# Handing a fused decoder kernel its input and memory rows also with the contraction dimension first

### Which function is being tuned?

```python
def rms_norm(x, g):
    y = x * lax.rsqrt(jnp.mean(x * x, axis=-1, keepdims=True) + EPS)
    return y * g

def memory_kv(mem, norm_g, w_kv):                     # mem (1, 256, 1024), w_kv (1024, 512)
    k, v = jnp.split(rms_norm(mem, norm_g) @ w_kv, 2, axis=-1)
    return k.reshape(B, M, 4, 64), v.reshape(B, M, 4, 64)

def mlstm_layer(x, norm_g, w_in, gate_bias, head_g, w_out, mem_k, mem_v, mq_g, mk_g):
    proj = rms_norm(x, norm_g) @ w_in                 # x (1, 256, 1024), w_in (1024, 2568)
    q, k, v, o, ifg, mq = jnp.split(proj, offs, axis=-1)
    ifg = ifg + gate_bias
    hm = mlstm_chunkwise(q, k, v, ifg[..., :4], ifg[..., 4:])
    hm = rms_norm(hm, head_g) * jax.nn.sigmoid(o)
    mo = memory_attention(mq, mem_k, mem_v, mq_g, mk_g)
    return x + jnp.concatenate([hm, mo], axis=-1) @ w_out

x = mlstm_layer(x, ...)                               # layer 0
x = x + swiglu(rms_norm(x, ffn_norm[0]), ...)         # dense, 3584 hidden
...                                                   # shared latent K/V, layer 1 attention
x = x + moe_ffn(rms_norm(x, ffn_norm[1]), ...)        # 8 experts, top 2
```

### What was edited?

The host hands over three more arrays: x and mem with the contraction dimension first, and all norm weights as 73 columns of 128. The kernel loads them beside the plain rows, which the residual and the sums of squares still read. The turns of x, mem and norm weights go, and with them GpSimd's thirteen transfers. The first loads come in another order, and on ScalarE and VectorE the work on the memory rows and on the memory query moves behind front_hi(5), front_lo(5) and the gate steps. GpSimd's list of norms and masks stays as it was.

```diff
+        memTs = carve(5632, KD, NMEM)
+        xTs = xn[:, :, :].rearrange("p a b -> p (a b)").rearrange("p (k s) -> p k s", k=KD)
...
 # SyncE
-            for t in range(NT):
-                sp.dma_start(xres[:, t], x_d[t * P:(t + 1) * P]).then_inc(S(f"x_in{t}"), 16)
+            def fill_xt(pair):
+                sp.dma_start(xTs[:, 2 * pair:2 * pair + 2, :], T["x_turned"][:, 2 * pair:2 * pair + 2, :]).then_inc(S(f"xt_in{pair}"), 16)
+            fill_xt(0)
             for part in range(2):
                 w0, view = FIRST[part], stream[0][1][:, 2 * part:2 * part + 2, :]
...
-            sp.wait_ge(S("x_in0"), 16)
-            for n in (1, 2):
-                fill_big(place[n], stream[n][1])
+            fill_xt(2)
+            fill_big(place[1], stream[1][1])
+            fill_xt(3)
+            fill_big(place[2], stream[2][1])
+            fill_big(place[3], stream[3][1])
+            for t in range(NT):
+                sp.dma_start(xres[:, t], x_d[t * P:(t + 1) * P]).then_inc(S(f"x_in{t}"), 16)
+            fill_big(place[4], stream[4][1])
...
+            fill_big(place[5], stream[5][1])
+            for half in range(2):
+                ks = slice(half * KH, (half + 1) * KH)
+                sp.dma_start(memTs[:, ks, :], T["mem_turned"][:, ks, :]).then_inc(S(f"memt_in{half}"), 16)
             for t in range(NT):
                 sp.dma_start(memS[:, t], mem_d[t * P:(t + 1) * P]).then_inc(S(f"mem_in{t}"), 16)
-            for n in (3, 4, 5):
-                fill_big(place[n], stream[n][1])
...
 # ScalarE
-            act.dma_start(grow[0:KD, :], T["a_norm"][0].rearrange("(k p) -> k p", p=P)).then_inc(S("a_gain_in"), 16)
+            act.dma_start(gains[:, :], T["gain_columns"]).then_inc(S("gain_in"), 16)
+            act.dma_start(xTs[:, 2:4, :], T["x_turned"][:, 2:4, :]).then_inc(S("xt_in1"), 16)
...
-            square("x0")
-            front_hi(2)
-            square("mem")
-            for b in range(4):
-                act.wait_ge(S("mem_t"), b + 1)
-                nc.scalar.activation(memhi[:, 2 * b:2 * b + 2, :].rearrange("p a s -> p (a s)"), PS[:, b, :], ACT.Copy).then_inc(S("mem_high"), 1)
-            front_hi(3)
+            first_split_high(3)
+            front_hi(2)
+            front_hi(3)
+            square("x0")
             act.wait_ge(S("through"), through("gmq.1"))
...
             front_hi(4)
-            act.wait_ge(S("sums"), nidx["mem"] + 1)
-            for t in range(NT):
-                last = nc.scalar.activation(mqS[:, t], PS[:, 4 + t, 2 * AH:2 * AH + MW], ACT.Copy, scale=rx[:, t:t + 1])
-            last.then_inc(S("mqS"), 1)
-            act.wait_ge(S("mqS"), 1)
-            square("mq0")
             act.wait_ge(S("gate_raw"), 1)
...
             last.then_inc(S("qN"), 1)
+            for half in range(2):
+                act.wait_ge(S(f"memt_in{half}"), 16)
+                ks = slice(half * KH, (half + 1) * KH)
+                nc.scalar.activation(memhi[:, ks, :], memTs[:, ks, :], ACT.Copy).then_inc(S("mem_high"), 1)
+            square("mem")
+            act.wait_ge(S("sums"), nidx["mem"] + 1)
+            for t in range(NT):
+                last = nc.scalar.activation(mqS[:, t], PS[:, 4 + t, 2 * AH:2 * AH + MW], ACT.Copy, scale=rx[:, t:t + 1])
+            last.then_inc(S("mqS"), 1)
+            act.wait_ge(S("mqS"), 1)
+            square("mq0")
             front_hi(6)
...
 # TensorE
-            keep_warm(6, 8)
-            for t in range(NT):
-                pe.wait_ge(S(f"x_in{t}"), 16)
-                for pair in range(4):
-                    last = turn_pair(xres, 2 * pair, t, pair)
...
-            keep_warm(6, 3)
+            keep_warm(6, 10)
             project("gmq", (4, 5), xhi, xlo, "x0")
-            pe.wait_ge(S("gain_in"), 16 * 13)
-            tr(PS[:, 7, 0:NG], grow).then_inc(S("gains_t"), 1)
-            for pair in range(4):
-                for t in range(NT):
-                    pe.wait_ge(S(f"mem_in{t}"), 16)
-                    last = turn_pair(memS, 2 * pair, t, pair)
-                last.then_inc(S("mem_t"), 1)
-            pe.wait_ge(S("gains"), 2)
             project("q", (6, 7), xhi, xlo)
-            pe.wait_ge(S("mem_low"), 4)
...
 # VectorE
             norm("x0")
-            front_lo(2)
...
-            norm("mem")
-            front_lo(3)
             front_lo(4)
-            norm("mq0")
             dve.wait_ge(S("consts"), 11)
             v.tensor_copy(maskk[:, :], mask_kq[:, :]).then_inc(S("masks_r"), 1)
...
             front_lo(5)
+            for half in range(2):
+                dve.wait_ge(S("mem_high"), half + 1)
+                ks = slice(half * KH, (half + 1) * KH)
+                v.tensor_tensor(memlo[:, ks, :], memTs[:, ks, :], memhi[:, ks, :].bitcast(F32), ALU.subtract).then_inc(S("mem_low"), 1)
+            norm("mem")
             front_lo(6)
             dve.wait_ge(S("gate_in"), 4)
...
             v.memset(v1[:, :, :, AV:VW], 1.0)
+            norm("mq0")
             dve.wait_ge(S("through"), through("k.1"))
```

More of the change, by code:

```diff
@@ L241, in build @@
         A0 = 4096
-        grow = arena[0:NG, A0:A0 + P]
+        memTs = carve(5632, KD, NMEM)
+        xTs = xn[:, :, :].rearrange("p a b -> p (a b)").rearrange("p (k s) -> p k s", k=KD)
         qN = carve(A0, NT, aqw)
@@ L605, in _ @@
                                pattern=[[-1, P]], channel_multiplier=1).then_inc(S("ident"), 1)
[L606 to L615, removed]
             def rstd_of(name):
@@ L735, in square @@
                 mflat = mix[:, :, :].rearrange("p a b -> p (a b)")
-                junk = {"mem": mflat, "x3a": mflat, "x3b": mflat[:, D:2 * D], "cq": xflat[:, 1024:2048]}.get(name, xflat)
+                junk = {"mem": mflat, "x3a": mflat, "x3b": mflat[:, D:2 * D], "x0": mflat, "cq": xflat[:, 1024:2048]}.get(name, xflat)
                 for g in range(groups(name)):
@@ L859, in front_hi, with first_split_high @@
                 last.then_inc(S("highs"), 1)
+            def first_split_high(pair):
+                act.wait_ge(S(f"xt_in{pair}"), 16)
+                for k in (2 * pair, 2 * pair + 1):
+                    last = nc.scalar.activation(xhi[:, k, :], xTs[:, k, :], ACT.Copy, scale=k_gain("a_norm", k))
+                last.then_inc(S("x0_high"), 1)
             def split_high(turned, done, gain_name, turn, bank, pair):
@@ L886, in out_gate @@
                 last.then_inc(S("og"), 1)
-            act.dma_start(grow[0:KD, :], T["a_norm"][0].rearrange("(k p) -> k p", p=P)).then_inc(S("a_gain_in"), 16)
+            act.dma_start(gains[:, :], T["gain_columns"]).then_inc(S("gain_in"), 16)
+            act.dma_start(xTs[:, 2:4, :], T["x_turned"][:, 2:4, :]).then_inc(S("xt_in1"), 16)
             act.wait_ge(S("consts"), 3)
             nc.scalar.activation(table[:, :], ones[0:1, 0:1], ACT.Copy)
-            act.wait_ge(S("gains"), 1)
-            split_high("x0_t", "x0_high", "a_norm", 0, 0, 0)
             act.wait_ge(S("first_in"), 16)
             nc.scalar.activation(whi[:, 0, FIRST[0]], ring[:, FIRST[0]], ACT.Copy).then_inc(S("first_high"), 1)
+            act.wait_ge(S("gain_in"), 16)
+            act.wait_ge(S("x0_high"), 1)
+            first_split_high(1)
             act.wait_ge(S(f"slot_full{place[0]}"), filled_at[0])
             nc.scalar.activation(whi[:, 0, FIRST[1]], ring[:, FIRST[1]], ACT.Copy).then_inc(S("highs"), 1)
-            act.wait_ge(S("x0_high"), 2)
-            split_high("x0_t", "x0_high", "a_norm", 2, 2, 2)
+            first_split_high(2)
             front_hi(1)
-            split_high("x0_t", "x0_high", "a_norm", 3, 3, 3)
+            first_split_high(3)
+            front_hi(2)
+            front_hi(3)
             square("x0")
-            front_hi(2)
-            square("mem")
-            for b in range(4):
-                act.wait_ge(S("mem_t"), b + 1)
-                nc.scalar.activation(memhi[:, 2 * b:2 * b + 2, :].rearrange("p a s -> p (a s)"), PS[:, b, :], ACT.Copy).then_inc(S("mem_high"), 1)
-            front_hi(3)
             act.wait_ge(S("through"), through("gmq.1"))
@@ L935, in _ @@
             act.wait_ge(S("heads_t"), 1)
+            act.wait_ge(S("mem_low"), 2)
             for b in range(2):
@@ L938, in _ @@
             last.then_inc(S("qT"), 1)
-            act.wait_ge(S("gains"), 2)
             front_hi(8)
@@ L1309, in _ @@
             pe.wait_ge(S("masks_r"), 1)
-            keep_warm(6, 8)
-            for t in range(NT):
-                pe.wait_ge(S(f"x_in{t}"), 16)
-                for pair in range(4):
-                    last = turn_pair(xres, 2 * pair, t, pair)
[L1315 to L1319, removed]
-            keep_warm(6, 3)
-            project("gmq", (4, 5), xhi, xlo, "x0")
-            pe.wait_ge(S("gain_in"), 16 * 13)
-            tr(PS[:, 7, 0:NG], grow).then_inc(S("gains_t"), 1)
-            for pair in range(4):
-                for t in range(NT):
-                    pe.wait_ge(S(f"mem_in{t}"), 16)
-                    last = turn_pair(memS, 2 * pair, t, pair)
```

(43 more changed lines are left out.)

### Where does the old version spend its time?

One profiled execution on the slowest core, in us unless ns is written; L12 is line 12 of the kernel. 1 busy time (PEld: TensorE's weight loads), 2 busy tenths in 40 slices (PEclk: granted clock), 3 DMA queues, 4 the chain that ended last, 5 costly groups with the idle time before them and its releaser, 6 DMA issues.

```text
span 1412.8 us, 19877 instructions
## 1 busy us (share of the span) xinstructions
PE 1406.3 (100%) x6721; PEld 1180.7 (84%) x6721; DVE 1217.8 (86%) x1186; ACT 956.6 (68%) x840; POOL 99.0 (7%) x147
## 2 busy tenths in 40 slices
PE   9999999999999999999999999999999999999999
PEld 9998888888998888888888888888888888888887
DVE  6486888878776898899999999999998999999887
ACT  7465544444685677777777777777777777777775
POOL 4020000000032020010010000001001000000000
PEclk9999999999999999999999999999999999999999
DMA  9454655554455799999999999999999999999995
GB/s 333 153 182 146 222 196 178 178 199 150 126 179 191 262 375 394 380 376 393 381 383 386 392 361 387 396 384 374 393 378 381 387 394 364 387 394 381 384 393 193
DMA packets 211824, 440.97 MB, mean 312 GB/s; under 512 B 16080, under 2 KB 56468, under 8 KB 211776
## 3 DMA queue, kind: packets, MB, share of 16 engines
q1 hardware_dynamic: 208352, 430.18, 83.3%
q0 software_dynamic: 3408, 10.16, 2.5%
q10 hardware_dynamic: 16, 0.00, 0.0%
HBM read 433.96 MB, written 6.33 MB: 312 GB/s over the span
## 4 chain that ended last, share of the span: by engine, by line
PE 98%; ACT 1%; DVE 1%; issue 0%; POOL 0%; ACTq 0%; DVEq 0%; POOLq 0%
PE PS L1731 21%; PE PS L1732 21%; PE PS L1735 21%; PE PS L1433 5%; PE PS L1434 5%; PE PS L1432 5%; PE PS L1164 3%; PE PS L1220 2%; PE PS L1212 2%; PE PS L1214 2%; PE PS L1271 1%; PE PS L1277 1%; PE PS L1274 1%; PE PS L1720 1%; PE PS L1194 1%; PE PS L1723 1%
## 5 line engine op out<-in xcount | busy, mean ns | idle before, releaser
L1886 DVE TENSOR_TENSOR wlo<-ring,whi 128x2048 fp32r<-128x2048 f32 x334 | 761.1, 2290 | 67.7 <-ACT whi L801 65.6
L801 ACT ACTIVATE whi<-ring 128x2048 fp32r<-128x2048 f32 x334 | 639.8, 1918 | 187.9 <-PE PS L1735 176.9
L1731 PE MATMUL PS<-whi,xhi 128*128 128x512 f32 x864 | 341.2, 395 | 0.0
L1732 PE MATMUL PS<-whi,xlo 128*128 128x512 f32 x864 | 336.5, 389 | 0.0
L1735 PE MATMUL PS<-wlo,xhi 128*128 128x512 f32 x864 | 231.1, 389 | 0.0
L1735 PEld LDWEIGHTS PS<-wlo,xhi 128*128 128x128 f32 x864 | 162.1, 188 | 33.9 <-DVE wlo L1886 0.3
L1731 PEld LDWEIGHTS PS<-whi,xhi 128*128 128x128 f32 x864 | 162.3, 188 | 32.7
L1732 PEld LDWEIGHTS PS<-whi,xlo 128*128 128x128 f32 x864 | 162.4, 188 | 32.2
L1731 PE MATMUL PS<-whi,hhi 128*128 128x512 f32 x440 | 171.4, 390 | 0.0
L1732 PE MATMUL PS<-whi,hlo 128*128 128x512 f32 x440 | 171.2, 389 | 0.0
L1735 PE MATMUL PS<-wlo,hhi 128*128 128x512 f32 x440 | 117.8, 390 | 0.0
(11 more groups left out here) (390 smaller groups left out, 1596.7 us busy)
## 6 DMA issues: line engine op xcount, KB each, us to landing
ring<-in_moe_w_gate_up SPq DMA_DIRECT2D x448, 512.0 KB, 6.8
ring<-in_moe_w_down SPq DMA_DIRECT2D x224, 512.0 KB, 7.1
ring<-in_dense_w_gate_up SPq DMA_DIRECT2D x56, 512.0 KB, 4.5
ring<-in_dense_w_down SPq DMA_DIRECT2D x28, 512.0 KB, 4.3
ring<-in_a_w_in SPq DMA_DIRECT2D x12, 768.0 KB, 7.7
ring<-in_mem_w_kv SPq DMA_DIRECT2D x4, 1024.0 KB, 5.5
ring<-in_a_w_out SPq DMA_DIRECT2D x4, 1024.0 KB, 5.0
ring<-in_b_w_out SPq DMA_DIRECT2D x4, 1024.0 KB, 4.9
```

Source lines behind the costliest of these rows:

```text
L801: nc.scalar.activation(whi[:, j, :], ring[:, h * SLOT:(h + 1) * SLOT], ACT.Copy).then_inc(S("highs"), 1)
L1731: mm(out_, lhsT=xh, rhs=whi[:, j, c0:c0 + HD], start=begin, stop=False)
L1732: mm(out_, lhsT=xl, rhs=whi[:, j, c0:c0 + HD], start=False, stop=False)
L1886: v.tensor_tensor(wlo[:, j, :], ring[:, h * SLOT:(h + 1) * SLOT], whi[:, j, :].bitcast(F32), ALU.subtract).then_inc(S("lows"), 1)
```

### How long did it take before?

| what | value |
|---|---|
| median of three runs | 1414.73 us (1414.15 to 1414.84) |
| profiled execution: its time, and the span of its trace | 1414.58 us, 1412.8 us |
| TensorE busy, share of the span | 1406.3 us, 100% |
| chain of work that ended last | PE 98%, ACT 1%, DVE 1% |
| granted TensorE clock, every slice | full speed (9 of 9 tenths shown) |
| DMA rate from 2 to 18 us | 297 to 412 GB/s |
| ScalarE, squares of the memory rows (square) | from 14.76 to 16.84 us |
| VectorE, gate steps behind the logarithm | from 32.70 to 36.40 us |
| VectorE, memory-query norm, sum to scaling | from 24.09 to 27.65 us |

### Did it help?

The edit cost 0.95% of the run time.

The kernel after takes 1427.94 us in the median of four runs (1427.63 to 1428.39), against 1414.56 us before: a ratio of 1.0095, with a 95% interval of 1.0078 to 1.0113. It is 13.4 us slower. The 1414.56 us are the median of four runs of the kernel before; the runs under The experiments are set against 19 runs of it, with a median of 1414.73 us. The profiled execution has a span of 1425.9 us, 13.1 us more than before.

A forecast was written before the change was run, and what follows sets the result against it. The prediction took TensorE to bound the kernel, heading 98% of the chain. Stalls of 9 and 5 us less 2.9 us saved made 11 us slower, perhaps another microsecond for slow restarts: 1426.0 us, range 1420.5 to 1430.0.

The forecast's parts named there:

- Masks behind the memory norm: Second k piece, low half: GpSimd's masks wait for ScalarE's late squares, then need 5.6 us; TensorE stalls 9 us.
- Query norm ahead of the next low half: In v0: memory cut, gate steps, query norm and k copy stand ahead of cut 7, which comes about 5 us late.
- Slow matmuls behind the pauses: Behind TensorE's pauses: perhaps another microsecond if it restarts slowly, as its first turns did.
- The early start: Up to the k projection: 2.9 us saved, from 25.85 to about 23 us; first product at about 6 us, not 8.06.
- Loads: Across the weight loads: the 2 MB more of loads stay ahead of their use, so no time lost.
- The sum: Whole kernel: 9 + 5 - 2.9 = 11 us slower, with nothing behind it to absorb that.

### Why was the prediction right in its direction and mechanism, and where its terms were off?

The main cause is the order of the lists on GpSimd and VectorE. The masks on GpSimd stand behind the memory norm, whose squares moved from about 15 to 30 us, and on VectorE the gate steps and the low half of the second k weight piece wait for the masks. TensorE stood 7.54 us there. With GpSimd's masks alone made ahead of the norms the kernel took 1422.14 us instead of 1427.94. The second cause is the memory-query norm, which stands on VectorE ahead of the k copy and the low half of the second v0 piece: 2.53 us of pause. With that norm alone moved behind them the kernel took 1422.98 us, and with both moves 1416.78 us. So two changes of order that touch no load and no turn take back 11.2 of the 13.4 us.

- **Masks behind the memory norm.** The prediction saw from the kernel before that the late squares would hold up the masks and these the low half of k, by following what each engine's list waits for, and put the pause at 9 us. It was 7.7 us (the high halves of the second k piece began at 28.97 us and take 2.77 us in the kernel before, so the low half could have begun at 31.74 us; it began at 39.45 us). The term that was too large is GpSimd's: 5.6 us from the sums to the last mask were read from the trace before, where the last select took 2.05 us. After, with VectorE idle, it took 0.63 us, and the stretch 4.1 us (32.16 to 36.26 us).
- **Query norm ahead of the next low half.** The prediction added a second pause in v0 of about 5 us to the first; it measured 2.7 us (50.72 to 53.40 us by the same reckoning). The step that failed is the plain sum of the two: TensorE came to v0 late from the first pause, so that less of the second was left. With the masks made early, and so the first pause gone, the second was 4.80 us, near the figure that was predicted.
- **Slow matmuls behind the pauses.** The prediction named a slow restart as perhaps 1 us, and its forecast holds only about 0.2 us of it; measured 3.8 us: the two low halves took 1.33 and 1.00 us longer than before, the two sets of turns behind them 0.71 and 0.72 us. The granted clock stood at 0.50 for most of that time. This is the term that was most undersized. The Trainium skill's page "TensorE: Matmul & The Clock Gate" (Part 1, What's actually happening) says that the throttled state is the default and activity releases it, between 1.2 and 2.4 GHz; around the pauses the trace agrees, with a granted clock of 0.50 late in the long pause and behind both, and 1.00 once TensorE had worked again. At the head of the trace it does not: the first 2 us, in which TensorE had hardly worked, show 1.00.
- **The early start.** Without the turns k was to start 2.9 us earlier; measured 1.15 us (24.70 against 25.85 us), and 0.87 to 2.10 us in the three traces of the kernel after with another order on GpSimd or VectorE. The first product came at 7.35 us, not at about 6. The prediction took loads of 300 to 400 GB/s from the start; from 2 to 4 us they ran at 144 GB/s (354 GB/s before), and the first weight piece landed at about 6.7 us. TensorE paused 2.49 us ahead of that product, and its first eight products then took 2.58 us. With matmuls on the identity up to the start the eight took 1.51 us and k came 1.37 us earlier, though the total of that one run, 1427.48 us, hardly moved.
- **Loads.** That the 2 MB more of loads would stay ahead of their use held where the time went. With the same amount added to the kernel before, it took 2.8 us more, with no pause in k or v0; in the trace the loss lay ahead of the q projection.
- **The sum.** 7.7 + 2.7 + 3.8 - 1.15 is 13.0 us, against 12.98 us between the two traces at the start of memkv0. The prediction's 9 + 5 - 2.9 is 11.1 us, and its 1426.0 us lies 11.3 us above the 1414.73 us that it started from; 1427.94 us was measured. That it came so near is in part luck: the two pauses were 1.3 and 2.3 us too long, which hid most of the 3.8 us of slow matmuls and the 1.75 us by which the early start was too large.

The Trainium skill's page "Trainium Architecture — The Big Picture" (Inside one NeuronCore) says that each engine has its own stream of instructions and that they meet only through semaphores. That is how a norm could hold up masks that need nothing from it: the trace agrees, with GpSimd idle for 12.84 us ahead of the norm and VectorE for 13.08 us ahead of the masks.

### What carries over to other kernels?

When work is moved later, list every engine that waits for it, and then what stands behind that wait in the engine's own list, though it needs nothing of it: here constants that could have been ready at 5 us came at 36 us. Time saved ahead of such a wait is saved only if what ends the wait moves too: with the masks early TensorE reached v0 8.25 us sooner, and the low half that it then waited for came 5.97 us sooner. Price a pause of TensorE with the slow matmuls that follow it: here 10.4 us of pauses cost 3.8 us more.

### What did the runs show that was not expected?

Behind a pause of 2.53 us, short beside the 7.54 us one, the granted clock was at 0.50 from 54 to 56 us, with TensorE already at work again; a pause of 1.34 us, in the run with both moves, left it at 1.00.

At the start the granted clock does not tell the pace. The first eight products took 2.58 us in the kernel after and in the three runs with another order on GpSimd or VectorE, behind pauses of 2.40 to 2.80 us. From 7.3 to 9.7 us three of these traces show a clock of 1.00, and the one with the query norm moved back shows 0.50 to 0.54. Why they are equally slow stays open.

GpSimd's last select took 2.05 us before and 2.22 us in the kernel before with 2 MB more of loads, and 0.63 us in the kernel after and in its runs with the masks made first and with the query norm moved back. In the two slow cases VectorE was subtracting a 128x1536 piece at that moment (1.76 us), and in the latter the select ended 0.50 us behind the subtraction's end; in the kernel after and with the query norm moved back VectorE was waiting for that very mask. The Trainium skill's page "Trainium Architecture — The Big Picture" (What this means for kernel authors) says that VectorE and GpSimd share a port pair under an exclusive lock. These rows agree with it, though no run here was made to test it.

Why the first loads ran at 144 GB/s between 2 and 4 us was not tried. They differ from those before in their order, their shapes and the second queue, and none of these was run alone.
